# Both halves of the v weights' high-part copy issued at the next to last projection

### Which function is being tuned?

```python
h = rmsnorm(x, norm_mix_g[l]) * (1 + sc_m) + sh_m
z = h @ w_in_even[i]
u, v, b_gate, c_gate, x_in = jnp.split(z, split_pts, axis=-1)
y_a = chunk_sgu(u, v, sgu_norm_g[i], w_spatial[i], b_spatial[i])
y_b = short_gated_conv(b_gate, c_gate, x_in, conv_w[i])
y = jnp.concatenate([y_a, y_b], axis=-1) @ w_out_even[i]
...
x = x + g_m * y
...   # then the routed experts, layer by layer
```

### What does the change do?

In the loop over the 32 projections (`8 * KA` is 32), ScalarE copied the first half of `v_w` at u = 30, and the second half at u = 31, behind that turn's wait for the last projection (`proj_done`, 32). Now both copies stand at u = 30, each still behind the wait for its own half of the load. The semaphore counts stay as they were, and no other engine's code is changed.

```diff
-                if u >= 8 * KA - 2:
-                    k0 = (u - 8 * KA + 2) * (KD // 2)
-                    act.wait_ge(v_loaded, 16 * (u - 8 * KA + 3))
-                    a.activation(v_hi[:, k0:k0 + KD // 2, :], v_w[:, k0:k0 + KD // 2, :], ACT.Copy).then_inc(w_high, 1)
+                if u == 8 * KA - 2:
+                    for i in range(2):
+                        k0 = i * (KD // 2)
+                        act.wait_ge(v_loaded, 16 * (i + 1))
+                        a.activation(v_hi[:, k0:k0 + KD // 2, :], v_w[:, k0:k0 + KD // 2, :], ACT.Copy).then_inc(w_high, 1)
```

### Where does the old version spend its time?

How to read it: one execution, slowest core, us unless ns; L and a number is a source line. 1 busy time by engine, 2 the same in 40 slices (tenths; PEclk the granted TensorE clock), 3 DMA queues, 4 the chain that set the end, 5 groups by cost and what they waited for, 6 DMA issues and landing times.

```text
span 1711.7 us, 20220 instructions
## 1 busy us (share of the span) xinstructions
PE 1624.6 (95%) x7870; PEld 1350.8 (79%) x7870; DVE 1522.1 (89%) x1212; ACT 1037.9 (61%) x865; POOL 440.8 (26%) x225
## 2 busy tenths in 40 slices
PE   3999999998999999999999989899999999999992
PEld 3787777887788888888888869788888888888881
DVE  5898977467899999999999988899999999999997
ACT  7521113225777777777777634587777777777762
POOL 2122222223235332222322100014523232222310
PEclk9899999998999999999999999899999999999996
DMA  9799643306999999999999875399999999999986
GB/s 353 229 351 350 238 153 114 153 37 238 408 351 384 383 385 387 387 384 379 384 391 389 324 290 224 118 341 375 386 380 390 383 387 387 379 387 388 382 314 259
DMA packets 130906, 552.89 MB, mean 323 GB/s; under 512 B 28357, under 2 KB 47329, under 8 KB 81657
## 3 DMA queue, kind: packets, MB, share of 16 engines
q1 hardware_dynamic: 97514, 503.30, 77.2%
q0 software_dynamic: 18432, 33.60, 5.2%
q10 hardware_dynamic: 14864, 14.69, 2.5%
HBM read 534.69 MB, written 50.37 MB: 342 GB/s over the span
## 4 chain that ended last, share of the span: by engine, by line
PE 89%; DVE 6%; ACT 3%; DMA 2%; issue 1%; POOL 0%; SPq 0%; DVEq 0%; ACTq 0%
PE ps L1983 13%; PE ps L1986 13%; PE ps L1990 13%; PE ps L2000 7%; PE ps L2003 7%; PE ps L2007 6%; PE ps L1825 3%; PE ps L1826 3%; PE ps L1827 3%; PE ps L1777 3%; PE ps L2033 2%; PE ps L1955 2%; PE ps L1957 1%; PE ps L2133 1%; PE ps L1956 1%; PE ps L1858 1%
## 5 line engine op out<-in xcount | busy, mean ns | idle before, releaser
L1582 DVE TENSOR_TENSOR unit_low<-unit,unit_high 128x2048 fp32r<-128x2048 f32 x384 | 856.8, 2288 | 5.1 <-ACT unit_high L1060 5.1
L1060 ACT ACTIVATE unit_high<-unit 128x2048 fp32r<-128x2048 f32 x384 | 735.5, 1915 | 60.6 <-DMA unit<-in_moe_w_up_dram 21.5
L838 POOL DMA_INDIRECT expert_rows<-y_out,assignment x64 | 224.8, 3513 | 780.4 <-DVE y_out L1611 757.3
L1983 PE MATMUL ps<-unit_high,block_columns_high 128*128 128x512 f32 x1024 | 280.6, 396 | 4.5 <-ACT block_columns_high L982 4.5
L1990 PE MATMUL ps<-unit_high,block_columns_low 128*128 128x512 f32 x1024 | 274.4, 390 | 0.7 <-DVE block_columns_low L1587 0.7
L1986 PE MATMUL ps<-unit_low,block_columns_high 128*128 128x512 f32 x1024 | 274.5, 390 | 0.1
L1986 PEld LDWEIGHTS ps<-unit_low,block_columns_high 128*128 128x128 f32 x1024 | 192.2, 188 | 41.6 <-DVE unit_low L1582 0.5
L1990 PEld LDWEIGHTS ps<-unit_high,block_columns_low 128*128 128x128 f32 x1024 | 192.1, 188 | 41.4 <-DVE block_columns_low L1587 1.2
L1983 PEld LDWEIGHTS ps<-unit_high,block_columns_high 128*128 128x128 f32 x1024 | 188.1, 189 | 40.9 <-ACT block_columns_high L982 5.4
L2000 PE MATMUL ps<-unit_high,act_columns_high 128*128 128x512 f32 x512 | 143.3, 402 | 1.8 <-ACT act_columns_high L1079 1.8
L1079 ACT ACTIVATE act_columns_high<-ps 128x512 fp32r<-128x512 f32 x64 | 38.3, 599 | 172.3 <-PE ps L2033 172.3
(11 more groups left out here) (247 smaller groups left out, 1959.9 us busy)
## 6 DMA issues: line engine op xcount, KB each, us to landing
unit<-in_moe_w_gate_dram SPq DMA_DIRECT2D x128, 1024.0 KB, 7.8
unit<-in_moe_w_up_dram SPq DMA_DIRECT2D x128, 1024.0 KB, 7.4
unit<-in_moe_w_down_dram SPq DMA_DIRECT2D x128, 1024.0 KB, 8.4
cond_w<-in_w_ada_dram SPq DMA_DIRECT2D x80, 512.0 KB, 5.9
y_in<-expert_rows SPq DMA_DIRECT2D x16, 1024.0 KB, 7.1
x_rows<-in_x_dram SPq DMA_DIRECT2D x8, 1024.0 KB, 9.8
cond_w<-in_w_ada_dram SPq DMA_DIRECT2D x8, 1024.0 KB, 11.0
in_w<-in_w_in_even_dram ACTq DMA_DIRECT2D x12, 512.0 KB, 9.5
```

Source lines behind the costliest of these rows:

```text
L838: g.indirect_dma_start(out=y_dram[l], out_offset=bass.IndirectOffsetOnAxis(ap=index, axis=0), in_=src[:, :], in_offset=None, bounds_check= ...
L1060: a.activation(high[k][:, :], raw[i % SLOTS][:, :], ACT.Copy).then_inc(unit_high, 1)
L1582: v.tensor_tensor(low[i % SLOTS][:, :], raw[i % SLOTS][:, :], high[k][:, :].bitcast(F32), ALU.subtract)\
L1983: mm(dst, xT_hi[:, q, :], high[k][:, cols], start=q == 0, stop=False)
```

### What were the times without the change?

| | before |
|---|---|
| time, median of 3 | 1716.66 us |
| the profiled execution's span | 1711.7 us |
| PE busy | 1624.6 us (95%) |
| DVE busy | 1522.1 us (89%) |
| ACT busy | 1037.9 us (61%) |
| POOL busy | 440.8 us (26%) |
| PE in the chain that ended last | 89% of the span |

### What was expected?

TensorE was taken to set the end where the change acts: v starts at 235.35, plus 3.75 and 3.45 us, so its first tile ends at 242.55, 1.9 us later, giving 1718.5 us (range 1715.6 to 1720.6).

### Faster or slower?

New time over old: 1.0021, so close to no change.

The changed kernel takes 1721.06 us, the median of 15 runs (1719.13 to 1722.97), against 1717.05 us for the kernel before in the same comparison (15 runs, 1713.94 to 1721.59). The ratio is 1.0021 with a 95% interval of 1.0014 to 1.0028: 3.6 us slower (2.4 to 4.8). The profiled execution itself took 1720.37 us.

A forecast was written before the change was run, and what follows sets the result against it.

The forecast's parts named there:

- VectorE all but stops while GpSimd subtracts: VectorE's convolution: two operations take 2.60 us alone, 6.83 us beside GpSimd's first subtraction; the second adds another 4.54 us of standstill.
- the multiplications' end: VectorE's two multiplications that TensorE needs before v: their end moves from 230.77 to 235.31 us.
- the wait for the second low part goes and a longer one comes at the start of v: TensorE at v: the 2.38 us wait for GpSimd goes; v starts at about 235.35 after almost 5 us idle.
- the old wait and the low clock behind it: TensorE in v's first tile before the change: a 2.38 us wait, then 1.7 us of low clock.
- The low clock behind the wait: TensorE in v's first tile: 9 products at the low clock take 3.75 us, the 15 others 3.45 us.
- 1.9 us on the v stage: First v tile on TensorE: it ends at 242.55 us instead of 240.66, 1.9 us later.
- the delay reaches the end as it is: Behind v's first tile: TensorE is busy nearly without a break, so the 1.9 us reaches the end, 1718.5 us.
- the prediction's way to a slower end: First v tile: idle time keeps all 24 products at low clock, 10.1 us, about 1721.4 us; slower by over 0.2%: 0.14.

### Why was the prediction right in its mechanism and short in its size?

**The main cause.** The earlier copy lets GpSimd start its second subtraction while VectorE is in the third turn of the convolution, ahead of the two multiplications that TensorE needs before it can start on v. VectorE stands still for it a second time: its two operations take 11.03 us, where they took 6.83 us beside one subtraction and 2.60 us alone. TensorE waits 4.43 us for VectorE, instead of 2.38 us for GpSimd at a later place, and its first 12 products run at the low clock, instead of 9 behind the old wait. That makes the v stage 2.2 us longer, and the later start brought another 1.1 us at the router. With the early copies kept and the second subtraction alone held until behind the multiplications, the time was that of the kernel before (ratio 1.0001, 0.9992 to 1.0010).

**Where VectorE stands still.** The prediction read from two rows that VectorE all but stops while GpSimd subtracts. That held: 4.2 us more for one subtraction, 8.4 us for two. It forecast the multiplications' end at 235.31 us, and they ended at 234.99. The Trainium skill, on its page "SBUF — State Buffer", section "Who interferes with whom", says that a VectorE instruction with two SBUF inputs and a GpSimd instruction that reads SBUF contend for a shared pair of ports, and that whichever is issued first gets the pair while the other fully blocks. The trace agrees, with these two numbers, and also for the other direction: the second subtraction lasted 5.56 us, 1.0 us longer than the 4.54 us that it took before, and the operation of VectorE that had been held up by the first one ended 1.07 us behind that one's end. The starts alone don't always tell who waits: in the kernel before, the operation of VectorE that was held up beside the second subtraction (5.65 us) had started 0.03 us ahead of it.

**That one wait is traded for another.** The prediction said that the wait for the second low part goes and a longer one comes at the start of v. This held. That the old wait and the low clock behind it had a price of about 4.1 us was right as well: with the second subtraction nearly left out, neither appeared and the kernel was 3.9 us faster (2.4 to 5.5).

**The low clock behind the wait.** The prediction took 9 of the first tile's 24 products at the low clock, as in the kernel before; there were 12, in 5.21 us. Before, the granted clock was 1.00 through the whole wait of 2.38 us; now it fell within the idle time of 4.43 us (0.80 over it) and the tile began at the low level. The miss is 0.8 us, and a start of v 0.3 us ahead of the forecast made up for part of it. The low clock is the part that makes the stage slower at all: with the idle time filled by products that nobody reads, v started just as late, the first tile ran at full pace, the stage was 0.2 us shorter than in the kernel before, and the time was 0.7 us over it (-0.9 to 2.2).

**The step that failed: that the delay reaches the end as it is.** The prediction put 1.9 us on the v stage, and the trace shows 2.2 us (58.3 instead of 56.1). It then took TensorE as busy nearly without a break behind it and passed the 1.9 us on, for 1718.5 us. The measured difference was 3.6 us (2.4 to 4.8). Of the rest, the trace shows 1.1 us at the router: its last logits took 3.47 us instead of 2.17, at the low clock (granted 0.50), VectorE waited 1.21 us for them where it had not waited before, and the experts started 1.1 us later for it. 2.2 and 1.1 us are 3.2 of the 3.6, by the unrounded starts (2.18 and 1.06). So there is a stage behind v in which TensorE is not busy without a break (in the kernel before it stands idle for 1.0, 1.7 and 1.2 us at the router), and its length changed with the later start.

A later start is enough for it: the kernel before with 2.3 us of extra products in the v stage, and nothing else changed, showed the same 3.47 us at the router and took 2.9 us more (1.2 to 4.6). In the profiled executions, the three kernels whose v stage was over 2 us longer lost 1.1 to 1.4 us between it and the experts, and the four others (the one before, and those with the subtraction held, left out, or the idle time filled) lost none, within 0.1 us of each other. In the three, the granted clock fell 1.1 to 1.9 us ahead of the last logits and stayed low for 10.2 us; in the four it fell 1.4 us or more behind their start, for 3.4 us in three of them, and in the one with the idle time filled not before 408.6 us.

**What the number owes to chance.** 0.4 us of the distance between 1718.5 and the measured 1721.06 us lie in the base: the kernel before took 1717.05 us in this comparison, not the 1716.66 that the prediction added to. And the prediction's way to a slower end, the low clock through all 24 products of the first tile, gave 1721.4 us, close to what was measured; that is luck, since the trace has 12 of them at the low clock and most of the rest of the loss at the router.

**What stays open.** Each kernel has one trace, so it isn't shown that every execution of the changed kernel loses this at the router. The times can't settle it: the kernel before with only the extra products and the changed kernel with its two copies made one instruction (1.9 us over, 0.0 to 3.9) allow for a loss there and for none. The granted clock of all executions speaks for one, without naming the stage: its mean is 0.9761 in the changed kernel, 0.9766 and 0.9763 in these two, and 0.9777 to 0.9792 in the kernel before and in those with the subtraction held, nearly left out, or the idle time filled. Why the clock fell ahead of the last logits there, and why it then stayed low for three times as long, no run here shows. The main cause doesn't hang on it. The Trainium skill, on its page "TensorE: Matmul & The Clock Gate", section "What's actually happening", says that the monitor behind the clock runs freely and does not start with the kernel; by that, work that comes later meets a fall of the clock at another place. The rows at the router agree with that (400.4 and 400.5 us of the span, with the last logits 2.8 us later), but no run here set the phase by itself.

### What carries over to other kernels?

Before a transfer, copy or subtraction is moved forward, look at what the engine that it shares ports with is doing at the new time, and whether another engine waits for that: here a 2.4 us wait was removed by putting 4.2 us of standstill ahead of something more urgent. In this kernel, GpSimd's subtraction stood better behind the last result that TensorE waits for than as early as possible: held back there, it gave the whole loss back, and gained nothing beyond that. And a delay of a few microseconds ahead of a stage with short chains and gaps may grow there, as it did here from 2.2 to 3.2 us, so the range around a small sum should be wider on that side.

### What did the runs show of the hardware?

Three forms of VectorE's operations stood still beside a subtraction of GpSimd: the scalar-tensor-tensor form (1.28 us alone, 5.51 at most in the changed kernel), the multiplication of two tiles in SBUF (1.23 alone, 5.44 with the copies made one instruction), and also the form with one tile and a scalar per partition, which met the first subtraction in the changed kernel with its second subtraction held back. Timeline of VectorE in that kernel:

```profile
222.38 4.82 DVE L1273 TENSOR_SCALAR conv_out<-conv_in,vector_columns 128x1024 f32<-128x1024 f32 x1
...
232.45 0.75 DVE L1273 TENSOR_SCALAR conv_out<-conv_in,vector_columns 128x1024 f32<-128x1024 f32 x1
```

It took 4.82 us instead of 0.75. And of two subtractions that were both ready, the second did not get through at once behind the first: in the changed kernel each of the two operations of VectorE was held up by one subtraction (5.51 and 5.48 us), and the second subtraction lasted 5.56 us, 1.0 us longer than before, which is the time that VectorE's first operation took to end (1.07 us behind the end of the first subtraction).
